# A tenth raw weight place in SBUF, from the room of GpSimd's DMA descriptor scratch

### Which function is being tuned?

```python
def conformer_conv(x, norm_g, w_in, b_in, dw, dw_b, ln_g, ln_b, w_out, b_out):
    u = rms_norm(x, norm_g) @ w_in + b_in
    a, gate = jnp.split(u, 2, axis=-1)
    u = depthwise_causal_conv(a * jax.nn.sigmoid(gate), dw, width=31) + dw_b
    return jax.nn.silu(layer_norm(u, ln_g, ln_b)) @ w_out + b_out
def sq_relu_mlp(x, norm_g, w_up, w_down):
    return jnp.square(jax.nn.relu(rms_norm(x, norm_g) @ w_up)) @ w_down
def reference(x, ...):
    x = x + conformer_conv(x, ...)
    x = x + sq_relu_mlp(x, mlp_norm_g[0], w_up[0], w_down[0])
    x = x + swa_sink_attention(x, ...)          # 16 heads, 2 KV heads, window 128
    return x + sq_relu_mlp(x, mlp_norm_g[1], w_up[1], w_down[1])
```

### What does the change do?

| chunk | before: waits for | after: waits for |
|---|---|---|
| 15 | split of 12 | nothing |
| 16 | use of 6 | split of 12 |
| 52, 53 | split of 43, use of 41 | split of 42, split of 43 |
| 65 | residual's room | residual's room |
| 66 | use of 49 | residual's room |
| 83, 84 | use of 66, 67 | use of 65, 66 |

```diff
-RAW_RING = 9
+RAW_RING = 10
 SPLIT_RING = 3
 EXTRA = 2
...
-    nc = bacc.Bacc("TRN2", target_bir_lowering=False, num_devices=CORES)
+    nc = bacc.Bacc("TRN2", target_bir_lowering=False, num_devices=CORES, dynamic_dma_scratch_size=2048)
```

### What does the profiler show before the change?

One profiled execution on the slowest core, in us unless ns is written; L12 is line 12 of the kernel. 1 busy time (PEld: TensorE's weight loads), 2 busy tenths in 40 slices (PEclk: granted clock), 3 DMA queues, 4 the chain that ended last, 5 costly groups with the idle time before them and its releaser, 6 DMA issues.

```text
span 374.6 us, 5849 instructions; the slowest of 8 cores (368.3 to 374.6 us)
## 1 busy us (share of the span) xinstructions
PE 344.2 (92%) x2412; PEld 280.7 (75%) x2412; DVE 163.8 (44%) x274; ACT 130.4 (35%) x221; POOL 81.2 (22%) x91
## 2 busy tenths in 40 slices
PE   0896999999599999999999999999998889999974
PEld 0895988886599999999999999999954533333311
DVE  1331121111945489888887756574227600001000
ACT  2120000007722466666666464634223613111000
POOL 0053233353500268443446000100010000000000
PEclk9999999999699999999999999999999999999999
DMA  7996995664089967664998658574999999999992
GB/s 134 348 329 163 298 316 173 163 163 163 0 269 325 342 231 228 240 234 161 241 343 321 229 193 264 197 270 164 302 306 340 336 337 351 339 336 341 343 371 63
DMA packets 19371, 96.12 MB, mean 257 GB/s; under 512 B 2272, under 2 KB 7696, under 8 KB 8592
## 3 DMA queue, kind: packets, MB, share of 16 engines
q1 hardware_dynamic: 13216, 90.91, 72.7%
q10 hardware_dynamic: 6096, 4.81, 5.9%
q0 software_dynamic: 32, 0.02, 0.0%
HBM read 91.84 MB, written 0.29 MB: 246 GB/s over the span
## 4 chain that ended last, share of the span: by engine, by line
PE 73%; DMA 14%; DVE 4%; ACT 2%; SPq 2%; POOL 1%; ACTq 1%; issue 1%; POOLq 0%; DVEq 0%
PE bank L408 27%; PE bank L386 16%; PE bank L410 12%; PE bank L419 10%; DMA w_raw<-in_w_all 9%; PE bank L431 4%; DMA tap_columns<-in_dw_rows 3%; DMA stack<-glu 3%; ACTq L327 1%; POOL diag L1062 1%; PE bank L578 1%; SPq L359 1%; DVE probs L1019 1%; PE bank L596 1%; ACT w_hi L658 1%
## 5 line engine op out<-in xcount | busy, mean ns | idle before, releaser
L833 DVE TENSOR_TENSOR w_lo<-w_raw,w_hi 128x1024 fp32r<-128x1024 f32 x64 | 80.7, 1288 | 23.8 <-ACT w_hi L658 23.8
L408 PE MATMUL bank<-operand,w_hi 128*128 128x384 f32 x256 | 73.8, 362 | 0.0
L408 PE MATMUL bank<-hidden,w_hi 128*128 128x384 f32 x256 | 73.5, 360 | 0.0
L658 ACT ACTIVATE w_hi<-w_raw 128x2048 fp32r<-128x2048 f32 x32 | 61.1, 1910 | 17.3 <-PE bank L410 17.3
L410 PE MATMUL bank<-hidden,w_lo 128*128 128x192 f32 x256 | 64.3, 251 | 0.0
L410 PE MATMUL bank<-operand,w_lo 128*128 128x192 f32 x256 | 63.9, 250 | 0.0
L410 PEld LDWEIGHTS bank<-hidden,w_lo 128*128 128x128 f32 x256 | 49.0, 191 | 0.0
L410 PEld LDWEIGHTS bank<-operand,w_lo 128*128 128x128 f32 x256 | 48.8, 191 | 0.0
L408 PEld LDWEIGHTS bank<-hidden,w_hi 128*128 128x128 f32 x256 | 48.1, 188 | 0.0
L408 PEld LDWEIGHTS bank<-operand,w_hi 128*128 128x128 f32 x256 | 48.0, 187 | 0.0
L1112 POOL TENSOR_TENSOR hidden<-relu_squared,hidden 128x192 fp32r<-128x192 f32 x32 | 33.0, 1042 | 63.4 <-ACT hidden L715 63.4
(11 more groups left out here) (180 smaller groups left out, 361.8 us busy)
## 6 DMA issues: line engine op xcount, KB each, us to landing
w_raw<-in_w_all SPq DMA_DIRECT2D x63, 1024.0 KB, 8.5
w_raw_in_lo<-in_w_all SPq DMA_DIRECT2D x9, 1024.0 KB, 17.8
w_raw_in_hi<-in_w_all SPq DMA_DIRECT2D x8, 1024.0 KB, 16.2
w_raw_in_residual<-in_w_all SPq DMA_DIRECT2D x4, 1024.0 KB, 28.0
stack<-glu ACTq DMA_DIRECT2D x32, 110.0 KB, 6.1
w_raw_in_hi<-in_w_all SPq DMA_DIRECT2D x2, 512.0 KB, 10.3
residual<-in_x_t SPq DMA_DIRECT2D x2, 444.0 KB, 8.6
squares<-bias_scratch ACTq DMA_DIRECT2D x2, 384.0 KB, 12.8
```

Source lines behind the costliest of these rows:

```text
L408: pe.matmul(bank[:, 0:2 * W], wh[:, kk, js], operand.rearrange("p h t -> p (h t)"), start=start, stop=False)
L658: act.activation(hi_of(c)[:], raw(c)[:], ACT.Copy).then_inc(w_hi_done, 1)
L833: ins = dve.tensor_tensor(out=lo_of(c)[:, cols], in0=raw(c)[:, cols], in1=hi_of(c)[:, cols].bitcast(F32), op=ALU.subtract)
```

### How long did it take before?

| what | value |
|---|---|
| time, median of 3 runs | 373.98 us |
| span of the profiled execution, slowest core (core 5) | 374.6 us |
| spans of the 8 cores | 368.3 to 374.6 us |
| PE busy | 344.2 us (92%) |
| DVE / ACT / POOL busy | 163.8 / 130.4 / 81.2 us |
| bytes moved by DMA, mean rate | 96.12 MB, 257 GB/s |
| chain that ended last: PE / DMA | 73% / 14% |
| DMA of weight chunks in that chain | 9% |

### Did it help?

The edit saved 0.65% of the run time.

| | before | after |
|---|---|---|
| time, median | 373.98 us (372.96 to 374.29, six of 7 runs; the seventh 424.41) | 370.81 us (370.32 to 372.75, 7 runs) |
| ratio, 95% interval | | 0.9935 (0.9913 to 0.9957) |
| span of the profiled execution, slowest core | 374.6 us | 368.5 us (core 0) |
| spans of the 8 cores | 368.3 to 374.6 us | 364.3 to 368.5 us |
| PE busy | 344.2 us (92%) | 342.9 us (93%) |

The kernel is faster by 0.65%: by the ratio 2.4 us (1.6 to 3.3), by the medians 3.2 us. The spans of the two profiled executions differ by 6.1 us, which is far more. The profiled execution of before was a long one, and that of after the shortest of its seven: in all that follows a run's time stands about 1.8 us above its slowest core's span (after: 370.32 beside 368.5; another run of before: 373.94 beside 372.1), so a span of 374.6 us belongs to a time near 376.4, not to 373.98.

A forecast was written before the change was run, and what follows sets the result against it. Weight transfers were taken to bound the kernel only at its end, with DMA full from 262 us. One chunk fewer there lands 3.1 us earlier, a gain of 3.0 us: 373.98 - 3.0 = 371.0 us, range 370.0 to 372.8 us.

The forecast's parts named there:

- The bytes ahead bound the last chunks, not a missing place: In the tail, chunks come late because of bytes ahead in full DMA; PE waits 1.84 us for the first, 0.52 last.
- The gain is one chunk at 338 GB/s, 3.1 us of landing: At the end, one 1.05 MB chunk fewer in the saturated stretch moves the last landing from 368.5 to 365.4 us.
- TensorE hides almost nothing, the last product ends 1.9 us behind the last landing: At the end, the last product ends near 367.3 us; TensorE without waits would reach 366.4, so the gain is 3.0 us.
- Loads into the quiet stretch around 90 us: Chunk 15 loads without waiting near 90 us, DMA 0.30 busy; each later release serves the chunk one number higher.
- The smaller scratch is off the end's path: The smaller descriptor scratch serves one GpSimd transfer and does not touch the path to the kernel's end.
- The other side: Early transfers collide in the first 100 us, TensorE waits 1 to 2 us, tail rate drops: 374.9 us; slower, chance 0.04.

### Why was the prediction right, and which of its steps missed?

Forecast were 371.0 us, a range of 370.0 to 372.8 us, and a gain of 3.0 us. The kernel took 370.81 us; the gain is 2.4 us by the ratio (1.6 to 3.3) and 3.2 us by the medians.

**The main cause, shown.** The kernel loads 96 MB of weights and other inputs, and from about 262 us until the last chunk has landed its DMA engines are full, at 296 to 306 GB/s in the first 10 us and 338 to 347 GB/s later. Before the change up to four of the last chunks came late on a core, and TensorE waited 2.0 to 4.1 us for them. The tenth place lets one chunk of 1.05 MB be loaded before that stretch, so everything in it lands earlier, and the waits are gone on all eight cores. The time from the first product of the attention layer to TensorE's last product was 99.8 to 102.0 us before and is 97.0 to 97.2 us after, and the rest of a core's span stayed (medians 269.6 and 269.7 us). With nine places and one load of that stretch left out the waits went as well (0 on three of the four cores whose mean granted clock was 0.98 or more, 1.2 us on the fourth). With the tenth place first filled at 283 us, in the full stretch, they stayed (0.7 to 2.8 us; median span of a core with that clock 369.1 us beside 369.35); with it first filled at 221 us the whole gain was there (370.12 us beside 373.94, ratio 0.9896, 0.9868 to 0.9924).

**"The bytes ahead bound the last chunks, not a missing place": right.** The two kernels with a late and a mid-kernel fill have the same number of places, and the loads from chunk 67 on wait for the same events; they differ only in what is already loaded when the transfers become full.

**"The gain is one chunk at 338 GB/s, 3.1 us of landing": right in kind, and near in size.** Counted from the first attention product, the median landing of the last chunk came at 94.5 us with nine places and one load left out, and at 98.0 us with nothing changed but the smaller scratch, on the same chip: 3.5 us. Between the two profiled executions, of the kernels before and after, it moved by 4.6 us. The excess is the rate. From the first attention product to the last landing a core moved 32.7 MB at 330 GB/s before and 31.6 MB at 335 GB/s after (medians of eight cores); the 1.1 MB are 3.3 us, and the rate makes the rest, an estimate from these figures. Most of that is not the change's doing: the median rate was also 333 to 334 GB/s with the smaller scratch alone and with the place filled late, which have as many bytes in the stretch as before. The profiled execution of before had the lowest rate of all, and was long as a whole, by about 2.4 us beside the median run.

**"TensorE hides almost nothing, the last product ends 1.9 us behind the last landing": this step missed.** It set the end at 367.3 us on core 5, with the pace of TensorE without waits at 366.4 (its terms, 359.3 us and four times 1.75, add up to 366.3). In the runs that pace is the end: 97.0 us from the first attention product on every core, of which TensorE works 92.7 us and waits 4.3 us for VectorE and ScalarE in the attention layer. From core 5's start that would give 268.99 + 97.0 = 366.0 us. On the three latest cores the last chunk lands at 95.1 to 95.2 us of that stretch, just as it is wanted, and on others up to 3.0 us early. With one more load left out of the changed kernel it landed at 90.8 us, and the stretch stayed at 97.0 us and the median span of a core at 366.7 us beside 366.65. So the change took all that this stretch had to give, and the bound moved from the transfers to the computation. The miss is 1.3 us on core 5 and hardly shows in the time. That the time came out so near the forecast is luck in part: with the smaller scratch alone the stretch took 100.0 us (median of four cores), so the computation's pace allowed a gain of 3.0 us there, close to the 3.1 us that the prediction had from the landing.

**"Loads into the quiet stretch around 90 us": happened, and doesn't matter.** The rate there rose from 96 to 152 GB/s. But the kernel that filled the place at 221 us, where the DMA engines have idle time as well (0.73 to 0.79 of the time busy from 210 to 262 us on its eight cores), gained as much. One detail of this step isn't so: it had every chunk behind the early one served one number higher at the same event. From chunk 16 to 25 the plan differs in more than that (the use of chunk 6 serves 18 in place of 16, the split of 15 serves 21 in place of 24); from chunk 26 on it holds. Nothing measured hangs on it, as the kernel with the old order of these chunks shows.

**"The smaller scratch is off the end's path": supported.** With it alone the waits for the last chunks stayed (0.5 to 3.5 us), and the median span of a core with a mean granted clock of 0.98 or more was 370.15 us (14 cores) beside 369.35 us (30 cores). These 0.8 us are within the spread of such spans, and a small cost isn't excluded.

**The other side** was a wait of 1 to 2 us in the first 100 us and a lower rate in the tail. Neither came: TensorE waited for 14.9 to 17.6 us in the first 120 us where it had been 15.4 to 18.6 us, and from the first attention product to the last landing the rate was 333 to 337 GB/s where it had been 325 to 334 (eight cores each).

In the Trainium skill the page "Perfetto Trace Analysis", section "Optimization Strategy", advises finding the gaps within one regime of a kernel, what ends them, and how that could start sooner, and says that regular gaps can mean too little SBUF for the next tile. Here the gaps were those of the last 15 us, and SBUF room did close them, but by being filled ahead of the full stretch (at 221 us, 41 us ahead of it); the same room filled inside it closed nothing.

### What carries over to other kernels?

Where a stretch at the end is bound by full transfers, ask how many bytes are left when it begins: a buffer more pays its bytes divided by the rate if it can be filled earlier, while the DMA engines have idle time, and nothing if it is first filled inside the stretch. The gain ends where the engine that waits reaches its own pace; leaving one load out measures both before any room is sought. And hold a profiled execution's span against the median time before two of them are subtracted: here the spans differ by 6.1 us and the times by 3.2 us.

### What did the runs show of the hardware?

GpSimd's one store, of 24 KB, worked from 2 KB a partition of descriptor scratch: it took 4.7 us from issue to landing after and 6.0 us before. The page "SBUF — State Buffer" of the Trainium skill, section "SBUF size: 192, 224, or 256?", counts 16 KiB a partition for that scratch and about 208 KiB that is left. The kernel before agrees: the tiles in its source add up to 207.8 KiB a partition. Those of the changed kernel make 215.8 KiB, so with one small store of this kind 8 KB of the 14 KB given up by the scratch could be used; whether a kernel with more such transfers could do the same no run here shows.

The time of a whole run spreads by 2.4 us over the seven runs of after (370.32 to 372.75), but the stretch from the first attention product to TensorE's last product repeats to 0.2 us over the eight cores of after (97.00 to 97.15 us), where nothing waits for a transfer. It is the finer measure of the two.
